# Moving gate products, decayed keys and a square root in an eight-core hybrid decoder step

## The chip, the cores and the metric

One Trainium2 chip, 8 cores. All cores run one program, each on its own part of the prompt and one of the eight new sequences; they exchange nothing. The metric is the device time of the slowest core, in microseconds (us).

## The reference, cut to what matters

One inference step of a one-layer trunk: D = 1024, a prompt of 1024 tokens, and 8 new sequences of 8 tokens with given states, all in float32. Two mixers stand side by side:

```
proj = u @ w_in                                   # q, k, v, g_gla, z_lr, x_rg, g_rg
log_a = log_sigmoid(z_lr @ w_gate + b) / 16       # GLA: S_t = diag(a_t) S_(t-1) + k_t^T v_t,  o_t = q_t S_t
xc = causal_conv(x_rg)                            # RG-LRU
r = sigmoid(xc @ w_a + b_a)                       # block-diagonal, 8 blocks of 64
i = sigmoid(xc @ w_x + b_x)
a = exp(-8 * softplus(-lam) * r)
h_t = a_t * h_(t-1) + sqrt(1 - a_t^2) * i_t * xc_t
y = concat(norm(o) * silu(g_gla), h * gelu(g_rg)) @ w_out
x = LN(alpha * x + y);  x = LN(alpha * x + swiglu(x))
```

The outputs are x of all tokens and the states of both mixers.

## The kernel before, in words

Each core owns 128 tokens of the prompt and one new sequence (8 tokens). It also gets the 896 tokens ahead of its own (PRE, zeros where there are none), since both recurrences need the past: 1032 columns in three chunks of CN = 344.

Stage one, "units": x_rg (tiles 0 to 3) and the keys (tiles 4 and 5) of all columns. A unit is one tile of 128 output columns times one chunk: 8 contraction steps of three products each, because each operand is split into a high and a low part (hi, lo). There are 18 units, 0 to 17. ScalarE makes the high parts (`tile_highs`) and reads a unit out of PSUM (`read`), VectorE makes the low parts (`tile_lows`). Between units TensorE does the gate products of the RG-LRU: `gates(c, j)` for block c of 128 channels (0 to 3) and third j of the columns, four calls each (L563), into PSUM banks 4 and 5 or 6 and 7. ScalarE follows with `rg_tanh(c, j)` (L956, L957), and after the third one with `rg_decays(c)` (a tanh and an exponential, L970, L971). VectorE does `rg_conv(c)`, `rg_decay(c)` (five operations, L1193 to L1200; the fourth signals `room_ready`), and after ScalarE's `rg_root(c)` (a square root, L977, that waits for `room_ready`) `rg_scan(c)`.

Stage two, the GLA state that the core's own tokens start from. VectorE's `decayed_keys(part)` (L1247) multiplies the keys of the 896 past tokens with their decays into kd, in parts cut at KD_CUTS. TensorE turns kd into token rows in four turns, `turn_kd(g)` (L581), of 2, 2, 1 and 2 tiles of 128 tokens (TURNS); turn 0 stands in the middle of unit 17, turn 1 behind it. ScalarE's `kdt_highs(g)` (L964) and VectorE's `kdt_lows(g)` (L1254) split the result. `state_products(t)` then multiplies the turned keys with the raw x of past tile t, for t = 0 to 6: 24 products (L598 to L600), accumulated over t in four banks. It waits for `kdt_lows` of its turn and for `tile_lows` of tile 6 + t. Turn 2 stands behind t = 0, turn 3 behind t = 2, and the gates of the last block behind t = 1, 3 and 5. The sum is M = x^T kd; ScalarE copies each of its four banks to mt as soon as `m_last` says that it is final (L1035), and TensorE multiplies mt with the weights of v (L668), which gives the state.

Stage three, "own": 14 units of the core's own 136 columns (v, q, the two gates; L679), read by ScalarE's `own_reads(n)`, with the attention of the own tokens in between. A PSUM bank is used again every third unit. Then the output projection (L795), a layer norm, gate and up products (L803), down products (L846), and a second layer norm.

Nothing plans the order: each engine runs a list that is written out by hand (the calls at the end of each engine's block), in order, and the lists are tied by semaphores. SP's list issues the loads. The weights come as 44 pieces of 1 MB into 8 slots (L382); some of the first eight slots hold raw tiles until then, so pieces 3 and 4 wait for `m_done`, counted by the state tiles (piece 3 for t = 5, the list being in order), and piece 5 for `m_last`.

The lines that the change touches: KD_CUTS and its assertion; `turn_kd` (the waits for `kd_ready`); the loop over `state_products` (the gates of block 3); ScalarE's list around `rg_root(3)`; `decayed_keys` (its wait for `proj_read`) and VectorE's list from `rg_conv(3)` to `tile_lows(12)`.

Of the kernel before, what the change touches and what calls it, by code (L numbers as in the profile page):

```python
# [29 lines left out]
P = 128  # L30
# [5 lines left out]
PRE = SEQ - OWN  # L36
# [3 lines left out]
CN = T // NCH  # L40
# [67 lines left out]
UNITS = [(t, k) for k in range(NCH) for t in (0, 1)] + [(t, k) for t in range(2, N_WT) for k in range(NCH)]  # L108
# [15 lines left out]
    return [i for i, (c0, c1, k0, k1) in enumerate(parts) if c0 <= c < c1 and k0 <= k < k1][0]  # L124


KD_CUTS = [0, 2 * CN, PRE]
TURNS = [(0, 2), (2, 4), (4, 5), (5, 7)]
assert TURNS[2][1] * P <= KD_CUTS[1]


class Steps:
# [11 lines left out]
def build(nc, xt01, xt2, xn, xo, zw_in, w01_in, wt, stream, par_in, gw_in, wgate_in, state_in,  # L144
          y_out, st_out_d, sp_out, ss_out):
    with ExitStack() as ctx:
# [30 lines left out]
        def sem(name):  # L177
            return ctx.enter_context(nc.semaphore(name))
# [88 lines left out]
        def pa(a, n):  # L267
            return par[:, a:a + n]
# [18 lines left out]
        proj_done, proj_read, lowrank_done, lowrank_read = (  # L287
            sem(n) for n in ("proj_done", "proj_read", "lowrank_done", "lowrank_read"))
        exp_done, soft_ready, cum_ready, ex_ready, kd_ready, be_ready = (
            sem(n) for n in ("exp_done", "soft_ready", "cum_ready", "ex_ready", "kd_ready", "be_ready"))  # L290
# [27 lines left out]
        def tile_slot(n):  # L318
            return RING_TILES.index(n) % RING if n in RING_TILES else RING + COLUMN_TILES.index(n)
# [163 lines left out]
        def _(pe):  # L483
# [83 lines left out]
            def turn_kd(g):  # L567

                if g == 0:
                    pe.wait_ge(ident_made, 1)  # L570
                    pe.wait_ge(kd_ready, 1)
                    pe.wait_ge(gates_read, 2 * NCH + 2)
                if g == 3:
                    pe.wait_ge(kd_ready, 2)
                if g >= 2:
                    pe.wait_ge(kdt_low, g - 1)
                t0, t1_ = TURNS[g]
                for t in range(t0, t1_):
                    for p in range(2):
                        at_ = (t - t0) * 2 * P + p * P  # L580
                        ins = pe.transpose(ps[6 + g % 2][:, at_:at_ + P], kd[:, p, t * P:(t + 1) * P], ident[:, :])  # L581
                ins.then_inc(kd_turned, 1)
# [57 lines left out]
            for t in range(NT - 1):  # L640
                state_products(t, range(4))
                if t == 0:
                    turn_kd(2)
                if t == 2:
                    turn_kd(3)
                if t in (1, 3, 5):
                    gates(3, t // 2)
            state_products(NT - 1, range(4))

# [208 lines left out]
        def _(act):  # L858
# [115 lines left out]
            def rg_root(c):  # L974
                b = c % 2
                act.wait_ge(room_ready, c + 1)
                act.activation(tn[b][:, :], tn[b][:, :], ACT.Sqrt, scale=-1.0).then_inc(root_ready, 1)  # L977
# [60 lines left out]
            def own_reads(n):  # L1038
                act.wait_ge(own_done, n + 1)
                src = ps[n % 3][:, 0:W]  # L1040
                if n < 4:
                    ins = act.activation(v[:, n, :], src, ACT.Copy)
                elif n < 6:
                    ins = act.activation(qk[:, n - 4, :], src, ACT.Copy)
                elif n < 10:
                    ins = act.activation(gr[:, n - 6, :], src, ACT.Copy)
                else:
                    ins = act.activation(sg[:, n - 10, :], src, ACT.Silu)
                ins.then_inc(own_read, 1)
# [4 lines left out]
                act.activation(k2t[s][0:w, :], ps[4][0:w, 0:2 * P], ACT.Copy)  # L1054
                act.activation(vt[s][0:w, :], ps[5][0:w, :], ACT.Copy).then_inc(tok_ready, 1)

            for n in range(2):
                own_reads(n)
            rg_root(3)
            for n in range(2, 7):  # L1060
                own_reads(n)
            to_tokens(0)
            own_reads(7)
# [48 lines left out]
        def _(dve):  # L1112
# [13 lines left out]
            def tile_lows(n):  # L1126
                b = tile_slot(n)
                dve.wait_ge(tile_high, n - 1)
                dve.tensor_tensor(lo[b][:, :, :], raw[b][:, :, :], hi[b][:, :, :].bitcast(F32), ALU.subtract  # L1129
                                  ).then_inc(tile_low, 1)  # L1130
# [42 lines left out]
            def rg_conv(c):  # L1173

                if c >= 2:
                    dve.wait_ge(xc_used, c - 1)
                    dve.wait_ge(gates_done, NCH * (c - 1))
                dve.wait_ge(proj_read, UNITS.index((XR_TILES[c], NCH - 1)) + 1)
                x = xc[c % 2]
                step(dve.tensor_scalar(x[:, :], xr[:, c, 0:XW], cw[:, 0, c:c + 1], par[:, PA_CB + c:PA_CB + c + 1],  # L1180
                                       ALU.mult, ALU.add))
                for j in range(1, 4):
                    ins = dve.scalar_tensor_tensor(out=x[:, :], in0=xr[:, c, j:j + XW], scalar=cw[:, j, c:c + 1], in1=x[:, :],  # L1183
                                                   op0=ALU.mult, op1=ALU.add)
                    if j < 3:
                        step(ins)
                ins.then_inc(conv_ready, 1)

            def rg_decay(c):

                b = c % 2
                dve.wait_ge(decay_ready, c + 1)
                step(dve.scalar_tensor_tensor(out=tn[b][:, :], in0=t1[b][:, :], scalar=1.0, in1=tn[b][:, :],  # L1193
                                              op0=ALU.add, op1=ALU.mult))
                dve.tensor_scalar(t1[b][:, :], tn[b][:, :], -1.0, 1.0, ALU.mult, ALU.add)
                step(dve.scalar_tensor_tensor(out=tn[b][:, :], in0=tn[b][:, :], scalar=2.0, in1=tn[b][:, :],
                                              op0=ALU.subtract, op1=ALU.mult))

                dve.tensor_scalar(tn[b][:, :], tn[b][:, :], 0.0, None, ALU.min).then_inc(room_ready, 1)
                dve.scalar_tensor_tensor(out=t2[b][:, :], in0=t2[b][:, :], scalar=1.0, in1=xc[b][:, :],  # L1200
                                         op0=ALU.add, op1=ALU.mult).then_inc(xc_used, 1)

            def rg_scan(c):
                b = c % 2
                dve.tensor_copy(st_out[:, c, 0:HIST], xr[:, c, SEQ:SEQ + HIST])
                dve.tensor_copy(st_out[:, c, HIST:2 * HIST], xr[:, c, XR_N - HIST:XR_N])
                dve.wait_ge(root_ready, c + 1)
                dve.wait_ge(xc_used, c + 1)
                step(dve.scalar_tensor_tensor(out=t2[b][:, :], in0=t2[b][:, :], scalar=0.5, in1=tn[b][:, :],
                                              op0=ALU.mult, op1=ALU.mult))  # L1210

                dve.tensor_tensor(t1[b][:, 0:SEQ:P], t1[b][:, 0:SEQ:P], pa(PA_KEEP, NT + 1), ALU.mult)
                dve.memset(t1[b][:, H0:H0 + 1], 0.0)
                step(dve.tensor_copy(t2[b][:, H0:H0 + 1], par[:, PA_H0 + c:PA_H0 + c + 1]))
                step(dve.tensor_tensor_scan(hs[:, :], t1[b][:, :], t2[b][:, :], 0.0, ALU.mult, ALU.add))
                dve.tensor_copy(hs_own[:, c, 0:OWN], hs[:, PRE:SEQ])
                dve.tensor_copy(hs_own[:, c, OWN:W], hs[:, S0:S1])
                dve.tensor_copy(st_out[:, c, 2 * HIST:2 * HIST + 1], hs[:, SEQ - 1:SEQ])
                dve.tensor_copy(st_out[:, c, 2 * HIST + 1:2 * HIST + 2], hs[:, S1 - 1:S1]).then_inc(rg_done, 1)
# [21 lines left out]
            def decayed_keys(part):  # L1241
                cols = slice(*KD_CUTS[part:part + 2])
                if part == 0:
                    dve.wait_ge(ex_ready, 1)
                dve.wait_ge(proj_read, len(UNITS) - 1 + part)
                for p in range(2):
                    ins = dve.tensor_tensor(kd[:, p, cols], key[:, p, cols], soft[:, p, cols], ALU.mult)  # L1247
                ins.then_inc(kd_ready, 1)

            def kdt_lows(g):  # L1250
                t = slice(*TURNS[g])
                n = t.stop - t.start
                dve.wait_ge(kdt_high, g + 1)
                dve.tensor_tensor(kdt_l[:, t, :], ps[6 + g % 2][:, 0:n * 2 * P].rearrange("p (t n) -> p t n", t=n),  # L1254
                                  kdt_h[:, t, :].bitcast(F32), ALU.subtract).then_inc(kdt_low, 1)
# [13 lines left out]
            tile_lows(6)  # L1269
            rg_decay(1)  # L1270
            rg_conv(3)
            rg_scan(1)
            decayed_keys(0)
            tile_lows(7)
            kdt_lows(0)
            kdt_lows(1)
            decayed_keys(1)
            tile_lows(8)
            tile_lows(9)
            kdt_lows(2)  # L1280
            tile_lows(10)
            rg_decay(2)
            tile_lows(11)
            kdt_lows(3)
            tile_lows(12)
            rg_scan(2)
            rg_decay(3)
# [253 lines left out]
```

## Time and profile before

| | |
|---|---|
| device time, median of 3 runs | 313.78 us (313.45 to 314.36) |
| the profiled execution's own time | 315.21 us |
| its span, slowest core (core 5) | 313.3 us |
| spans of the eight cores | 308.3 to 313.3 us |
| TensorE busy | 297.6 us (95%) |
| VectorE busy | 137.5 us (44%) |
| ScalarE busy | 121.8 us (39%) |
| GpSimd busy | 15.1 us (5%) |

The span runs from the first to the last instruction of a core in one profiled execution; the execution's own time has the start and the end around it. Times in the views are microseconds from the span's start. PE is TensorE (PEld its weight loads), ACT is ScalarE, DVE is VectorE, SPq is the queue of SyncE that issues DMAs. Products are pipelined: one starts every 0.12 to 0.16 us, and the length of each reaches over the next ones. "L668" is line 668 of the kernel; buffer numbers are left out of names, so mt, ps or kd stand for all their parts. The clock that TensorE was granted is given as a share of full speed.

### The profile page before, as it was taken

Reading aid. Unit: us, or ns where it says so; the run is one execution under the profiler, and the core shown is the slowest. Engines: PE = TensorE matmul, PEld = TensorE weight load, DVE = VectorE, ACT = ScalarE, POOL = GpSimd, SP = SyncE. Lnnn points to the kernel's source line nnn. Section 1 sums busy time; section 2 is a strip of 40 time slices with the busy share of each in tenths; the row PEclk is TensorE's granted clock in tenths of the full one; section 3 lists DMA queues with packets and bytes.
Section 4 is the critical chain, followed back from the end, with each engine's and each line's share of the span. In section 5 each row is a group of like instructions: output and inputs, shape, how many; then the busy total and the mean of one; then the engine's idle time right before and its main releaser. Section 6 shows DMA issues by size and latency. Waiting matters only on the chain.

```text
span 313.3 us, 5516 instructions; the slowest of 8 cores (308.3 to 313.3 us)
## 1 busy us (share of the span) xinstructions
PE 297.6 (95%) x2368; PEld 280.6 (90%) x2368; DVE 137.5 (44%) x266; ACT 121.8 (39%) x212; POOL 15.1 (5%) x37
## 2 busy tenths in 40 slices
PE   7699999999999998999999999999999999999990
PEld 6588888789899997998999999999999999999980
DVE  1573683998997759528512780100000000002115
ACT  3662679996549767311672251000010002000113
POOL 1030000000000000000001330000000000000203
PEclk9689999999999999999899999999999999999996
DMA  6994045204048926999449877999999999950002
GB/s 118 335 307 144 3 92 179 69 0 137 17 129 312 328 89 172 320 323 384 148 149 269 265 255 240 292 274 289 270 290 287 281 293 282 291 180 2 0 2 71
DMA packets 13192, 61.75 MB, mean 197 GB/s; under 512 B 1776, under 2 KB 3696, under 8 KB 7536
## 3 DMA queue, kind: packets, MB, share of 16 engines
q1 hardware_dynamic: 13168, 61.40, 63.1%
q8 instruction: 19, 0.31, 0.4%
q14 instruction: 5, 0.04, 0.0%
HBM read 58.44 MB, written 0.84 MB: 189 GB/s over the span
## 4 chain that ended last, share of the span: by engine, by line
PE 89%; DVE 4%; DMA 3%; ACT 2%; issue 1%; SPq 1%; ACTq 0%; DVEq 0%
PE ps L803 25%; PE ps L846 13%; PE ps L679 9%; PE ps L495 8%; PE ps L496 7%; PE ps L497 7%; PE ps L795 3%; PE ps L563 3%; DMA x<-xt 3%; PE ps L598 2%; PE ps L600 2%; PE ps L599 2%; PE ps L518 1%; PE ps L668 1%; PE ps L543 1%; PE ps L753 1%
## 5 line engine op out<-in xcount | busy, mean ns | idle before, releaser
L803 PE MATMUL ps<-x,slot 128*128 128x136 f32 x672 | 78.1, 279 | 0.4 <-ACT x L1095 0.4
L803 PEld LDWEIGHTS ps<-x,slot 128*128 128x128 f32 x672 | 77.9, 190 | 0.6 <-ACT x L1095 0.6
L495 PE MATMUL ps<-x_hl,hi 128*128 128x344 f32 x144 | 49.6, 345 | 4.1 <-DVE x_hl L1118 4.0
L496 PE MATMUL ps<-x_hl,hi 128*128 128x344 f32 x144 | 47.1, 327 | 0.0
L497 PE MATMUL ps<-x_hl,lo 128*128 128x344 f32 x144 | 46.9, 326 | 0.0
L846 PE MATMUL ps<-hid,slot 128*128 128x136 f32 x352 | 41.3, 279 | 0.0
L846 PEld LDWEIGHTS ps<-hid,slot 128*128 128x128 f32 x352 | 41.0, 190 | 0.0
L495 PEld LDWEIGHTS ps<-x_hl,hi 128*128 128x128 f32 x144 | 28.0, 194 | 11.7 <-DVE x_hl L1118 5.6
L1441 DVE TENSOR_TENSOR hid<-sl,ps 128x136 f32<-128x136 f32 x21 | 6.2, 296 | 68.6 <-PE ps L803 68.2
L1107 ACT ACTIVATE sl<-ps 128x136 f32<-128x136 f32 x21 | 6.0, 284 | 67.4 <-PE ps L803 67.4
L679 PE MATMUL ps<-x_own,slot 128*128 128x136 f32 x224 | 28.9, 291 | 0.0
L679 PEld LDWEIGHTS ps<-x_own,slot 128*128 128x128 f32 x224 | 28.1, 200 | 0.6 <-issue 0.5
L496 PEld LDWEIGHTS ps<-x_hl,hi 128*128 128x128 f32 x144 | 28.1, 195 | 0.2
L497 PEld LDWEIGHTS ps<-x_hl,lo 128*128 128x128 f32 x144 | 28.1, 195 | 0.0
L1087 ACT ACTIVATE sqr<-cen 128x136 f32<-128x136 f32 (+1 forms) x12 | 4.0, 353 | 51.5 <-DVE cen L1384 51.4
L1129 DVE TENSOR_TENSOR lo<-raw,hi 128x1024 fp32r<-128x1024 f32 x11 | 13.3, 1220 | 8.6 <-ACT hi L870 8.6
L598 PE MATMUL ps<-kdt_h,hi 128*128 128x256 f32 x56 | 16.2, 289 | 0.0
L1183 DVE SCALAR_TENSOR_TENSOR xc<-xr,par,xc 128x1036 f32<-128x1036 f32 x12 | 15.6, 1298 | 0.4
L600 PE MATMUL ps<-kdt_h,lo 128*128 128x256 f32 x56 | 15.6, 279 | 0.0
L599 PE MATMUL ps<-kdt_l,hi 128*128 128x256 f32 x56 | 15.6, 279 | 0.0
L1118 DVE TENSOR_TENSOR x_hl<-x,x_hl 128x344 fp32r<-128x344 f32 (+1 forms) x16 | 10.7, 693 | 11.3 <-ACT x_hl L865 11.3
L795 PE MATMUL ps<-y,slot 128*128 128x136 f32 x128 | 15.2, 279 | 0.0
(220 smaller groups left out, 370.0 us busy)
## 6 DMA issues: line engine op xcount, KB each, us to landing
slot<-stream SPq DMA_DIRECT2D x44, 1024.0 KB, 6.0
x<-xt SPq DMA_DIRECT2D x11, 344.0 KB, 8.1
raw<-xn SPq DMA_DIRECT2D x7, 512.0 KB, 5.6
xs<-xc SPq DMA_DIRECT2D x8, 259.0 KB, 3.8
raw<-wt SPq DMA_DIRECT2D x4, 512.0 KB, 6.1
x_own<-xo SPq DMA_DIRECT2D x1, 544.0 KB, 13.1
y_out<-res SPq DMA_DIRECT2D x4, 136.0 KB, 1.8
raw<-w_in SPq DMA_DIRECT2D x4, 128.0 KB, 7.2
```

Source lines behind the costliest of these rows:

```text
L495: pe.matmul(out, high, xh[k][:, c, :], start=(c == 0), stop=False)
L496: pe.matmul(out, high, xl[k][:, c, :], start=False, stop=False)
L497: return pe.matmul(out, low, xh[k][:, c, :], start=False, stop=(c == KC - 1))
L598: pe.matmul(out, hi[b][:, d, :], kdt_h[:, t, :], start=(t == 0 and q == 0), stop=False)
L599: pe.matmul(out, hi[b][:, d, :], kdt_l[:, t, :], start=False, stop=False)
L600: ins = pe.matmul(out, lo[b][:, d, :], kdt_h[:, t, :], start=False, stop=(t == NT - 1 and q == 1))
L679: ins = pe.matmul(ps[n % 3][:, 0:W], weight(n * KC + c), x_own[:, c, :], start=(c == 0), stop=(c == KC - 1))
L795: ins = pe.matmul(ps[WO_BANKS[d % 3]][:, 0:W], weight(B_WO + b), y[:, c, :], start=first, stop=last)
L803: return pe.matmul(ps[2 * m + f % 2][:, 0:W], weight(B_GU + (2 * f + m) * KC + c), x1[:, c, :], start=(c == 0), stop=(c == KC - 1))
L846: ins = pe.matmul(ps[4 + d % 2][:, 0:W], weight(B_DN + b), hid[:, f, :], start=(f == 0), stop=(f == NF - 1))
L1129: dve.tensor_tensor(lo[b][:, :, :], raw[b][:, :, :], hi[b][:, :, :].bitcast(F32), ALU.subtract).then_inc(tile_low, 1)
L1183: ins = dve.scalar_tensor_tensor(out=x[:, :], in0=xr[:, c, j:j + XW], scalar=cw[:, j, c:c + 1], in1=x[:, :], op0=ALU.mult, op1=ALU.add)
```

## The change

It does four things. The gates of block 3 are issued behind state tiles 0, 2 and 4 and no longer behind 1, 3 and 5. `decayed_keys` works in three parts (344, 344 and 208 columns) where it had two (688 and 208); the first part stands ahead of `rg_scan(1)`, the second behind it, and turn 1 waits for the second part. On VectorE `rg_decay(2)` moves ahead of `tile_lows(10)`, and `kdt_lows(3)` ahead of `tile_lows(11)`. On ScalarE `rg_root(3)` moves ahead of the first own reads. No operation on data is added or dropped, apart from the split of the two multiplications into two each.

```diff
-KD_CUTS = [0, 2 * CN, PRE]
+KD_CUTS = [0, CN, 2 * CN, PRE]
 TURNS = [(0, 2), (2, 4), (4, 5), (5, 7)]
-assert TURNS[2][1] * P <= KD_CUTS[1]
+assert TURNS[0][1] * P <= KD_CUTS[1] and TURNS[2][1] * P <= KD_CUTS[2]
...
                     pe.wait_ge(ident_made, 1)
                     pe.wait_ge(kd_ready, 1)
                     pe.wait_ge(gates_read, 2 * NCH + 2)
-                if g == 3:
-                    pe.wait_ge(kd_ready, 2)
+                if g in (1, 3):
+                    pe.wait_ge(kd_ready, g // 2 + 2)
...
                     turn_kd(2)
                 if t == 2:
                     turn_kd(3)
-                if t in (1, 3, 5):
+                if t in (0, 2, 4):
                     gates(3, t // 2)
             state_products(NT - 1, range(4))
...
-            for n in range(2):
-                own_reads(n)
             rg_root(3)
-            for n in range(2, 7):
+            for n in range(7):
                 own_reads(n)
             to_tokens(0)
...
-                dve.wait_ge(proj_read, len(UNITS) - 1 + part)
+                dve.wait_ge(proj_read, len(UNITS) - 2 + part)
...
             tile_lows(6)
             rg_decay(1)
             rg_conv(3)
+            decayed_keys(0)
             rg_scan(1)
-            decayed_keys(0)
+            decayed_keys(1)
             tile_lows(7)
             kdt_lows(0)
             kdt_lows(1)
-            decayed_keys(1)
+            decayed_keys(2)
             tile_lows(8)
             tile_lows(9)
             kdt_lows(2)
+            rg_decay(2)
             tile_lows(10)
-            rg_decay(2)
+            kdt_lows(3)
             tile_lows(11)
-            kdt_lows(3)
             tile_lows(12)
             rg_scan(2)
             rg_decay(3)
```

## Rows read from the trace of the kernel before

**Rows 1.** The head of the page.

```profile
span 313.3 us, 5516 instructions; the slowest of 8 cores (308.3 to 313.3 us)
```

**Rows 2.** Waits, 84 to 130 us: who waited for whom, us in total, times, longest.

```profile
PE ps L668 <- ACT mt L1035: 1.2, 1, 1.2
...
PEld ps L598 <- DVE kdt_l L1254: 0.5, 1, 0.5
...
PE ps L581 <- issue: 0.5, 1, 0.5
```

**Rows 3.** Timeline of TensorE: start, length, line, operation, [idle before, releaser].

```profile
94.72 0.32 PE L497 MATMUL ps<-x_hl,lo 128*128 128x344 f32 x1
95.52 0.63 PE L581 MATMUL ps<-ident,kd 128*128 128x128 f32 x4 [0.48 <-issue]
...
98.22 0.36 PE L598 MATMUL ps<-kdt_h,hi 128*128 128x256 f32 x1
...
117.71 0.28 PE L600 MATMUL ps<-kdt_h,lo 128*128 128x256 f32 x1
117.92 0.51 PE L563 MATMUL ps<-xc,gw 64*64 64x344 f32 x2
...
118.66 0.39 PE L598 MATMUL ps<-kdt_h,hi 128*128 128x256 f32 x1
...
121.47 0.28 PE L600 MATMUL ps<-kdt_h,lo 128*128 128x256 f32 x1
122.98 3.78 PE L668 MATMUL ps<-slot,mt 128*64 128x128 f32 x64 [1.23 <-ACT mt L1035]
126.69 13.24 PE L679 MATMUL ps<-x_own,slot 128*128 128x136 f32 x112
```

**Rows 4.** Timeline of ScalarE, same columns.

```profile
96.78 0.60 ACT L964 ACTIVATE kdt_h<-ps 128x512 fp32r<-128x512 f32 x1
...
112.20 0.55 ACT L956 ACTIVATE t<-ps,pk 128x346 f32<-128x346 f32 x1 [3.00 <-PE ps L563]
...
113.21 1.28 ACT L977 ACT_TABLE_LOAD   x1
...
116.54 1.28 ACT L956 ACT_TABLE_LOAD   x1
118.79 0.55 ACT L956 ACTIVATE t<-ps,pk 128x344 f32<-128x344 f32 x1 [0.97 <-PE ps L563]
...
122.26 2.04 ACT L1035 ACTIVATE mt<-ps 128x512 f32<-128x512 f32 x4
...
131.00 1.28 ACT L977 ACT_TABLE_LOAD   x1
```

**Rows 5.** Timeline of VectorE, same columns.

```profile
93.75 1.66 DVE L1247 TENSOR_TENSOR kd<-key,soft 128x688 f32<-128x688 f32 x2
...
97.42 0.69 DVE L1254 TENSOR_TENSOR kdt_l<-ps,kdt_h 128x512 fp32r<-128x512 f32 x1 [0.87 <-ACT kdt_h L964]
...
99.74 0.65 DVE L1247 TENSOR_TENSOR kd<-key,soft 128x208 f32<-128x208 f32 x2
...
104.61 0.42 DVE L1254 TENSOR_TENSOR kdt_l<-ps,kdt_h 128x256 fp32r<-128x256 f32 x1
...
106.07 1.23 DVE L1193 SCALAR_TENSOR_TENSOR tn<-t,tn 128x1036 f32<-128x1036 f32 x1
...
110.98 1.22 DVE L1129 TENSOR_TENSOR lo<-raw,hi 128x1024 fp32r<-128x1024 f32 x1
```

**Rows 6.** Line 382, 117.9 to 118.2 us: one DMA issue, and issue to landing.

```profile
L382 SPq DMA_DIRECT2D slot<-stream x1: 328/328/328, 118.0 to 118.0; - x1
...
DMA to landing us min/median/max: 7.5/7.5/7.5
```

**Rows 7.** Windows: length, busy PE PEld DVE ACT POOL; PEclk, DMA share, GB/s.

```profile
127.00:163.00 36.00, 36.00 (x301) 34.50 (x300) 15.13 (x43) 15.24 (x28) 0.00 (x0) 0.95 0.78 269
...
154.00:156.00 2.00, 2.00 (x12) 2.00 (x11) 1.31 (x2) 1.90 (x3) 0.00 (x0) 0.52 0.67 279
```

## The prediction

> **What bounds the kernel now.** I read three views in this order. The page's head gives the span, 313.3 us on core 5; the other seven end between 308.3 and 313.3 us, and all eight run one program [rows 1]. TensorE is busy nearly throughout, so an edit that only reorders work can gain only where TensorE stands still. The second view is the list of waits between 84 and 130 us, the stretch that the diff edits. TensorE has three pauses there [rows 2]. The largest, 1.2 us, is ahead of L668 (the first product with mt) and is put down to ScalarE's copy of mt. One of 0.5 us stands ahead of L581, the transposes of kd. A third, 0.5 us of weight loads ahead of L598, is put down to VectorE's kdt_l and overlaps transposes that are still running. The same list on each of the other seven cores shows the 1.2 us and one 0.5 us ahead of L581, so the slowest core is typical here. The third view, the timelines of the engines, tells why.
>
> **The pause at L668.** In what follows p0 to p6 are the seven state tiles of state_products, 24 products each. The gates (3,2) stand between p5 and p6: L563 at 117.92, p6 from 118.66 to its last product at 121.47, then nothing until L668 at 122.98 [rows 3]. ScalarE takes those gates at 118.79, having idled 0.97 us for them, does both tanh and the two decay functions, and reaches the mt copies only at 122.26 [rows 4]. The first copy could have gone once the first quarter of p6 was done, about 118.66 + 5 x 0.12 + 0.28 = 119.5. So ScalarE, held up by late gates, is what the end of this stage waits for.
>
> **The pause at L581.** Within unit 17 the last product ahead of turn 0 starts at 94.72, the transposes only at 95.52 [rows 3]; a product takes its 0.16 us, so 0.64 us are lost. VectorE multiplies 688 columns of kd for both halves at 93.75, 1.66 us, ending at 95.41 [rows 5]. That is the wait.
>
> **The change, part by part.**
>
> Gates one tile forward. gates(3,j) move from behind p1, p3, p5 to behind p0, p2, p4. The four calls of each, their semaphores and their number stay; TensorE does the same work between p0 and the end of p6. One state tile is 121.47 - 118.66 + 0.12 = 2.93 us [rows 3], so the gates (3,2) reach ScalarE at about 118.79 - 2.93 = 115.86. From there to the mt copies ScalarE needs the same 122.26 - 118.79 = 3.47 us [rows 4]: 119.33, before the first quarter of p6 is done. Is ScalarE free at 115.86? The tanh of gates (3,1), at 112.20 now, can start at 109.27; two of them take 1.01 us, to 110.28. Then come a table load, the root of block 2, the hi copy of tile 12 and another load: 113.21 to 117.82 now, 4.61 us [rows 4], so to 114.89. It is free 0.97 us early. In place of 122.26 the copies then follow p6: the last product ends at 121.47 + 0.28 = 121.75, and the fourth copy, a quarter of 2.04 us, near 122.3. L668 needs the fourth quarter of mt only after 24 of its 64 instructions, 24 x (126.69 - 122.98) / 64 = 1.39 us into it [rows 3], so no wait is left there.
> What L668 gains has two ends. Following p6 like another product, it starts 0.12 us after 121.47, at 121.59: a gain of 1.39 us. With the seam that the gates show (117.71 to 117.92, 0.21 us) it starts at 121.68: 1.30 us. I take the middle, **1.35 us**, as its operands differ from both.
> On the table loads the trace and a page can be weighed. Each load row is 1.28 us, and 113.21 is the very end of the tanh before it [rows 4]. The Trainium skill, page "ScalarE: Activation LUTs", section "What ACT_TABLE_LOAD costs", counts a drain of about 1.38 us on top of each load. By that rule two switches cost 2.76 us more, 0.97 of which is free; ScalarE would reach mt at about 121.1, L668 would follow 0.72 us later as now, and the gain would be 1.1 us. The trace shows no such gap, so the sum keeps the rows.
>
> Decayed keys in thirds. The instruction pair of 688 columns (1.66 us) becomes two of 344; with the pair of 208 columns at 0.65 us [rows 5] a column costs 1.01 / 480 = 2.1 ns per pair and the fixed part is 0.21 us, so a pair of 344 takes 0.94 us and VectorE loses 0.2 us. The first third goes ahead of the second scan, so kd's first columns are ready one scan sooner, and the 0.64 us ahead of L581 go. But they come back at p0, which needs kdt_l of the first tiles. VectorE starts that at 97.42, after idling 0.87 us for ScalarE's kdt_h at 96.78, and ends at 98.11 [rows 4, 5]; p0 starts at 98.22 [rows 3]. ScalarE copies kdt_h only after the tanh of gates (2,2), with a table load ahead of them that follows the read of unit 16, none of which is moved. The 0.87 us of VectorE idleness also hides the extra 0.2 us. The pause becomes one ahead of p0: **0**, with 0 and 0.64 us as its ends; I take 0, since the row of kdt_h is nearer to p0 than the transposes are.
>
> VectorE's order behind it. The five operations of rg_decay(2) go ahead of the lows of tile 10, and the kdt_l of the last turn ahead of tile 11. kdt_l of turn 2 ends at 105.03; rg_decay(2) takes 106.07 to 110.98, 4.91 us; a low 1.2 us [rows 5]. Tile 10's low then ends by 105.03 + 4.91 + 1.2 = 111.1. p4 needs it. What stands ahead of p4 on TensorE is the same in both orders, so it starts as now, two tiles ahead of the seam at 117.71 + 0.12: 117.83 - 2 x 2.93 = 111.97. So 0.9 us cover it: **0**. The root of block 2 finds its input by 109.9, the root starting at 111.6. p5 needs the last kdt_l and tile 11's low, due 0.7 and 1.9 us behind it, by 113.0, and starts behind p4 and the gates, at 111.97 + 2.93 + 0.83 = 115.7; tile 12's low follows its hi copy at about 114.8 and p6 starts at 118.7.
>
> Root of block 3. It issues a table load and a root, no DMA. Now it stands behind two own reads at 131.00 [rows 4]; moved ahead, it runs while ScalarE has nothing to read, between mt and the first own unit. TensorE had no idle time in the own stage anyway (36.00 of 36.00 us [rows 7]): **0**. Its input from rg_decay(3) comes 3 us sooner too.
>
> SP's queue. Piece 3 of the weights waits for p5, and p5 now ends one set of gates later, 118.66 - 117.92 = 0.74 us. It goes out at 118.0 and lands 7.5 us later [rows 6], and the pieces after it follow in turn; 126.3 is still ahead of own unit 6, which starts at 126.69 + 6 x 13.24 / 7 = 138.0, or 1.35 us sooner: **0**.
>
> **The sum** is -1.35 - 0 = -1.35 us. For the profiled execution, 315.21 us around a span of 313.3, that is 313.86 us. That execution stands 1.43 us over the median of the shown runs, 313.78; taken from the median, the forecast is 312.4 us. Behind L668 nothing takes the gain back: the own stage has no stall, and its waits all hang on TensorE's own products. What is late next is TensorE itself.
>
> **The rivals.** About 0.3%, or 0.94 us, is what a measurement of this kernel can tell from no change.
> First, no change that can be told. The slowest of eight cores sets the time, and core 5 loses most of 1.8 us in the own stage to a clock at its lower level, 1.2 of 2.4 GHz: 0.95 granted over those 36 us, 0.52 from 154 to 156 us, after small products and transposes [rows 7]. Such stretches weigh more than the gain and need not fall alike in every execution; with one more on the slowest core the net would be +0.45 us, 314.2; a gain cut by half gives 313.1. For it speaks the scatter of the three runs, 0.9 us; against it, that the pause is on all eight cores. Chance 0.19.
> Second, more: the 0.64 us ahead of L581 also reach the end, if ScalarE's kdt_h comes sooner than I reckon. 312.43 - 0.64 = 311.8 us. Against it stand the 0.87 us of VectorE's wait. Chance 0.08.
> Third, slower: p4 waits for the low of tile 10, now queued behind rg_decay(2) on VectorE. Each us beyond the 0.9 us of cover stops TensorE. It decides the sign once VectorE is 0.9 + 1.35 = 2.25 us later than reckoned; at 3.3 us late the kernel takes 314.8 us. For it speaks that in-order queue; against it, that even from today's start at 106.07 the low would end at 112.2, 0.2 us late. Chance 0.04.
>
> **How the numbers follow.** The forecast, -1.3 to -1.4 us, has the remaining 0.69. The range goes from the second rival with the shown runs' lower scatter, 311.8 - 0.4 = 311.4, to a gain cut by half with half their upper scatter, 313.1 + 0.3 = 313.4, which takes in a good part of the first rival. Faster by over 0.3% (below 312.84) are the forecast but for a few hundredths, and the second rival: 0.74. Within 0.3%: 0.22. Slower: 0.04.
>
> **What would show it.** Right: no idle time ahead of L668, which starts within 0.25 us of p6's last product; ScalarE's tanh of the last gates between p4 and p5, its mt copies each behind a quarter of p6; no wait ahead of L581; a wait of about 0.6 us ahead of p0 put down to kdt_l. Wrong: TensorE idle ahead of p4, p5 or p6 or of the gates; mt copies still behind the decay functions; or p0 starting right behind the transposes, which would be the second rival.

## The result and the profile after

Twenty runs of each kernel on one chip gave a median of 312.94 us after the change against 314.98 us before. The ratio is 0.9938, with a 95% interval of 0.9917 to 0.9958: 1.95 us faster. Three executions of each kernel took 336 us or more; the medians include them, the ratio leaves them out. A second comparison, among the experiments below, gave 0.9951 [0.9928, 0.9974], 1.5 us. The profiled execution took 311.64 us, and its slowest core was core 2. First the head of its page, span and busy time of each engine:

```profile
span 309.9 us, 5518 instructions; the slowest of 8 cores (305.6 to 309.9 us)
...
PE 296.1 (96%) x2368; PEld 279.1 (90%) x2368; DVE 137.8 (44%) x268; ACT 122.0 (39%) x212; POOL 15.0 (5%) x37
```

The two instructions more than in [rows 1] are the split of the multiplications. The spans differ by 3.4 us, but this is not yet the gain: two kernels must be compared from a common mark. I take the first call of the gates (2,2), ahead of turn 0; the edits start to act on TensorE behind it. The last stretch is from there to the first own product (L679). On core 5 of before it begins at 126.69 - 36.42 = 90.27, on core 2 of after at 123.38 - 35.29 = 88.09. So 2.2 of the 3.4 us lie ahead of the first place where an edit acts on TensorE. The table holds differences of start times on TensorE, on the slowest core of each profiled execution, in us, worked out before rounding:

| | before | after | difference |
|---|---|---|---|
| gates (2,2) to turn 0 | 5.25 | 4.61 | -0.64 |
| gates (2,2) to p0 | 7.96 | 7.90 | -0.06 |
| p0 to the last product of p6 | 23.25 | 23.53 | +0.28 |
| last product of p6 to L668 | 1.51 | 0.21 | -1.30 |
| L668 to the first own product | 3.71 | 3.65 | -0.06 |
| gates (2,2) to the first own product | 36.42 | 35.29 | -1.14 |

Over the eight cores the last line is 36.39 to 36.54 us in before and 35.25 to 35.29 us in after. **The schedule is 1.1 us shorter, on every core.** The list of waits, 84 to 130 us, has lost its 1.2 us ahead of L668 [rows 2]:

```profile
ACT t L956 <- PE ps L563: 1.2, 2, 1.0
...
PEld ps L598 <- DVE kdt_l L1252: 0.6, 1, 0.6
...
PE ps L598 <- DVE kdt_l L1252: 0.4, 1, 0.4
```

What is left for TensorE is one wait of 0.4 us for kdt_l, ahead of p0. The timeline of TensorE beside [rows 3]:

```profile
92.55 0.32 PE L497 MATMUL ps<-x_hl,lo 128*128 128x344 f32 x1
92.70 0.60 PE L581 MATMUL ps<-ident,kd 128*128 128x128 f32 x4
...
95.03 0.60 PE L581 MATMUL ps<-ident,kd 128*128 128x128 f32 x4
95.99 0.39 PE L598 MATMUL ps<-kdt_h,hi 128*128 128x256 f32 x1 [0.36 <-DVE kdt_l L1252]
...
110.08 0.28 PE L598 MATMUL ps<-kdt_h,hi 128*128 128x256 f32 x1
...
113.05 0.51 PE L563 MATMUL ps<-xc,gw 64*64 64x344 f32 x2
...
116.76 0.28 PE L598 MATMUL ps<-kdt_h,hi 128*128 128x256 f32 x1
...
119.52 0.28 PE L600 MATMUL ps<-kdt_h,lo 128*128 128x256 f32 x1
119.73 3.71 PE L668 MATMUL ps<-slot,mt 128*64 128x128 f32 x64
```

Turn 0 follows its unit at once (92.55, 92.70), and the pause stands ahead of p0, with the releaser that kdt_l is. The last gates are at 113.05, one state tile ahead of the last, and L668 follows the last product of p6 after 0.21 us. ScalarE, beside [rows 4]:

```profile
108.26 1.28 ACT L977 ACT_TABLE_LOAD   x1
109.56 1.07 ACT L977 ACTIVATE tn<-tn 128x1036 f32<-128x1036 f32 x1
110.53 1.05 ACT L870 ACTIVATE hi<-raw 128x1024 fp32r<-128x1024 f32 x1
111.60 1.28 ACT L956 ACT_TABLE_LOAD   x1
113.93 0.55 ACT L956 ACTIVATE t<-ps,pk 128x344 f32<-128x344 f32 x1 [1.04 <-PE ps L563]
...
116.24 1.25 ACT L971 ACTIVATE t<-t,pk 128x1036 f32<-128x1036 f32 x1
117.68 2.76 ACT L1035 ACTIVATE mt<-ps 128x512 f32<-128x512 f32 x4 [0.19 <-PE ps L600]
```

ScalarE waits for the last gates, 1.04 us, and later for TensorE's final products (0.19 us): its four mt copies take 2.76 us where they took 2.04, since each now follows a quarter of p6. The engine that held TensorE up is now held up by it. VectorE, beside [rows 5]:

```profile
87.13 0.94 DVE L1245 TENSOR_TENSOR kd<-key,soft 128x344 f32<-128x344 f32 x2
...
95.25 0.69 DVE L1252 TENSOR_TENSOR kdt_l<-ps,kdt_h 128x512 fp32r<-128x512 f32 x1 [0.82 <-ACT kdt_h L964]
...
102.10 1.23 DVE L1191 SCALAR_TENSOR_TENSOR tn<-t,tn 128x1036 f32<-128x1036 f32 x1
...
107.01 1.22 DVE L1127 TENSOR_TENSOR lo<-raw,hi 128x1024 fp32r<-128x1024 f32 x1
```

The first third of kd is done 4.6 us ahead of turn 0. The low of tile 10, behind rg_decay(2), ends at 108.23, 1.85 us ahead of p4 at 110.08.

Behind the first own product nothing was shortened. The windows of the whole own stage, from its first product to L795, on core 2 and on core 0 (length, busy times, granted clock, DMA share, GB/s), and two microseconds of it on core 2:

```profile
123.38:159.66 36.28, 36.28 (x302) 34.79 (x301) 14.83 (x42) 12.98 (x25) 0.00 (x0) 0.95 0.85 287
...
123.25:157.87 34.62, 34.62 (x302) 33.12 (x301) 14.83 (x42) 12.98 (x25) 0.00 (x0) 1.00 0.89 298
...
151.00:153.00 2.00, 2.00 (x10) 2.00 (x10) 1.00 (x2) 1.35 (x2) 0.00 (x0) 0.50 0.46 184
```

A core takes 34.62 us here at full clock, or 36.28 us where part of the stage is granted the lower of the two levels, 1.2 of 2.4 GHz: 1.66 us more. In the profiled execution of before six of the eight cores had the long stage, in that of after two. The ten profiles show no sign that the edits decide it: with the old order of the gates 6, 2, 2, 3 and 2 cores had it (15 of 40), with the new order 2, 3, 2, 4 and 3 (14 of 40).

### The profile page after: what moved, and what is told of

Read it like the earlier page. It is cut to its first block, busy times and chain, and to the rows that moved or that the text cites. A ratio compares the mean times of both kernels' runs of the same rounds, so it can differ in the third digit from the quotient of the medians.

```text
span 309.9 us, 5518 instructions; the slowest of 8 cores (305.6 to 309.9 us)
## 1 busy us (share of the span) xinstructions
PE 296.1 (96%) x2368; PEld 279.1 (90%) x2368; DVE 137.8 (44%) x268; ACT 122.0 (39%) x212; POOL 15.0 (5%) x37
## 4 chain that ended last, share of the span: by engine, by line
PE 83%; DVE 5%; DMA 4%; SPq 3%; ACT 3%; issue 1%; ACTq 0%; DVEq 0%
PE ps L803 25%; PE ps L846 13%; PE ps L679 9%; PE ps L495 6%; PE ps L496 5%; PE ps L497 5%; DMA x<-xt 4%; PE ps L795 3%; PE ps L563 3%; PE ps L598 2%; PE ps L599 2%; PE ps L600 2%; SPq L338 1%; PE ps L668 1%; PE ps L543 1%; PE ps L753 1%
## 5 line engine op out<-in xcount | busy, mean ns | idle before, releaser
L495 PE MATMUL ps<-x_hl,hi 128*128 128x344 f32 x144 | 48.4, 336 | 3.7 <-DVE x_hl L1116 3.7
L496 PE MATMUL ps<-x_hl,hi 128*128 128x344 f32 x144 | 46.0, 319 | 0.0
L497 PE MATMUL ps<-x_hl,lo 128*128 128x344 f32 x144 | 45.9, 319 | 0.0
L495 PEld LDWEIGHTS ps<-x_hl,hi 128*128 128x128 f32 x144 | 27.0, 188 | 11.2 <-issue 5.2
L679 PE MATMUL ps<-x_own,slot 128*128 128x136 f32 x224 | 28.9, 291 | 0.0
L679 PEld LDWEIGHTS ps<-x_own,slot 128*128 128x128 f32 x224 | 28.1, 200 | 0.6 <-issue 0.5
L496 PEld LDWEIGHTS ps<-x_hl,hi 128*128 128x128 f32 x144 | 27.1, 188 | 0.3
L497 PEld LDWEIGHTS ps<-x_hl,lo 128*128 128x128 f32 x144 | 27.1, 188 | 0.0
L795 PE MATMUL ps<-y,slot 128*128 128x136 f32 x128 | 15.2, 279 | 0.0
L795 PEld LDWEIGHTS ps<-y,slot 128*128 128x128 f32 x128 | 15.0, 190 | 0.0
```

What stands on the lines that cost most here:

```text
L495: pe.matmul(out, high, xh[k][:, c, :], start=(c == 0), stop=False)
L496: pe.matmul(out, high, xl[k][:, c, :], start=False, stop=False)
L497: return pe.matmul(out, low, xh[k][:, c, :], start=False, stop=(c == KC - 1))
L679: ins = pe.matmul(ps[n % 3][:, 0:W], weight(n * KC + c), x_own[:, c, :], start=(c == 0), stop=(c == KC - 1))
L795: ins = pe.matmul(ps[WO_BANKS[d % 3]][:, 0:W], weight(B_WO + b), y[:, c, :], start=first, stop=last)
```

## The experiments

The theories: the gates carry the whole gain, some 1.1 us, and the rest of the first comparison is chance (A); or all of the 2 us is schedule (B); or the moved orders on VectorE and ScalarE carry a part (C); or the thirds do (D). All eight kernels ran against the kernel before, four on one chip and four on another. "Stretch" is the last line of the table above.

| kernel | gates (2,2) to p0 | p0 to last of p6 | last to L668 | stretch | gain of the stretch | measured ratio [interval] |
|---|---|---|---|---|---|---|
| before, again | 7.96 | 23.22 | 1.51 | 36.42 | 0 | 1.0011 [0.9984, 1.0039] |
| after, again | 7.90 | 23.53 | 0.21 | 35.28 | 1.14 | 0.9951 [0.9928, 0.9974] |
| gates alone | 7.96 | 23.43 | 0.21 | 35.24 | 1.18 | 0.9945 [0.9919, 0.997] |
| thirds alone | 7.90 | 23.25 | 1.52 | 36.38 | 0.04 | 1.0013 [0.999, 1.0035] |
| orders alone | 7.97 | 23.23 | 1.51 | 36.41 | 0.01 | 0.9982 [0.9949, 1.0015] |
| thirds, earlier tanh | 7.30 | 23.22 | 1.51 | 35.73 | 0.69 | 0.9968 [0.9937, 0.9998] |
| after, earlier tanh | 7.30 | 23.47 | 0.21 | 34.62 | 1.80 | 0.9914 [0.988, 0.9947] |
| the same, gates ahead of the turn | 7.30 | 23.29 | 0.21 | 34.45 | 1.97 | 0.9927 [0.9898, 0.9956] |

**The kernel before once more**, unchanged.

> The kernel before, once more. It shows how far one execution differs from the next and how many of the eight cores run the own stage in 36.28 us (with a stretch at the lower clock, six cores in the trace of before) and how many in 34.62 us (two). Theory A (the changed kernel gains 1.1 us by its schedule; the other 0.8 us of its measured 2 us is how the lower clock fell): the count is again well over two of eight if the old schedule draws the stretch, or near four of eight if six was chance. From the gates (2,2) to the first own product 36.4 us on every core. Ratio 1.000 within 0.2%.

The ratio is 1.0011, its interval holds 1. This is what a comparison of a kernel with itself gives here.

**The kernel after once more**, unchanged.

> The changed kernel, once more. Theory A: from the gates (2,2) to the first own product 35.28 us again on every core, 1.14 us under before; the count of cores with the long own stage may differ from two of eight, and the ratio lies between 0.9938 and 0.9965. Rival B (all of the 2 us is the schedule): ratio 0.993 to 0.995 whatever that count is.

The ratio is 0.9951. The schedule's 1.14 us of 314 us would be 0.9964, which this interval holds, and the first one (up to 0.9958) just does not. So a repeat draws the size toward the schedule's. It does not rule B out: B asked for 0.993 to 0.995, and 0.9951 stands at that edge.

**The gates alone**, in the kernel before:

```diff
-                if t in (1, 3, 5):
+                if t in (0, 2, 4):
                     gates(3, t // 2)
```

> The gates alone, one state tile forward; nothing else of the change. Theory A: the pause ahead of L668 falls from 1.51 us between starts to about 0.2 us, some 0.2 us comes back at the new seams of the gates, and the stretch from the gates (2,2) to the first own product falls from 36.4 to 35.3 us: all of the schedule's gain. Rival C (the other parts are needed: VectorE's old order makes a tile's lows late for p5 or p6, or the root of block 2 holds ScalarE): over 35.7 us, with a wait ahead of p4, p5, p6 or L668.

The timeline of TensorE, gates alone:

```profile
94.31 0.63 PE L581 MATMUL ps<-ident,kd 128*128 128x128 f32 x4 [0.48 <-issue]
...
97.02 0.36 PE L598 MATMUL ps<-kdt_h,hi 128*128 128x256 f32 x1
...
120.65 3.71 PE L668 MATMUL ps<-slot,mt 128*64 128x128 f32 x64
```

The pause ahead of turn 0 is there as before, that ahead of L668 is gone, and the stretch is as short as after the whole change (35.24 against 35.28). One line of the diff carries the gain. The 0.2 us that was to come back at the new seams of the gates did come back (p0 to the last product of p6 takes 23.43 us), but not at the seams: the ordinary products between them are slower, 0.1190 us from start to start where 0.1180 was measured before.

**The thirds alone**, in the kernel before:

```diff
-KD_CUTS = [0, 2 * CN, PRE]
+KD_CUTS = [0, CN, 2 * CN, PRE]
...
-                if g == 3:
-                    pe.wait_ge(kd_ready, 2)
+                if g in (1, 3):
+                    pe.wait_ge(kd_ready, g // 2 + 2)
...
-                dve.wait_ge(proj_read, len(UNITS) - 1 + part)
+                dve.wait_ge(proj_read, len(UNITS) - 2 + part)
...
+            decayed_keys(0)
             rg_scan(1)
-            decayed_keys(0)
+            decayed_keys(1)
...
-            decayed_keys(1)
+            decayed_keys(2)
```

> The decayed keys in thirds alone, the first ahead of the second scan. Theory A: turn 0 starts 4.6 us behind the gates (2,2) in place of 5.25, and p0 still 7.9 us behind them in place of 7.96, with the pause now ahead of p0; from there on as before, 36.35 us to the first own product, ratio 1.000 within 0.2%. Rival D (the pause ahead of the transposes reaches the end): p0 at 7.3, 35.8 us, ratio 0.998.

The timeline of TensorE, thirds alone:

```profile
94.69 0.60 PE L581 MATMUL ps<-ident,kd 128*128 128x128 f32 x4
...
97.98 0.39 PE L598 MATMUL ps<-kdt_h,hi 128*128 128x256 f32 x1 [0.36 <-DVE kdt_l L1254]
...
122.74 3.78 PE L668 MATMUL ps<-slot,mt 128*64 128x128 f32 x64 [1.24 <-ACT mt L1035]
```

Turn 0 comes 0.64 us sooner (4.61 against 5.25 us behind the gates), and p0 waits for kdt_l and starts where it did: 0.06 us sooner. The pause moved and all but kept its size. The slowest core, whose row stands in the table, is one of two with a stretch of 36.38 us; on the other six the products behind p0 are slower and the stretch is 36.54 to 36.56 us, some 0.13 us longer than before.

**The orders alone**: rg_decay(2) ahead of the low of tile 10, the last kdt_l ahead of that of tile 11, the last root ahead of the own reads.

```diff
-            tile_lows(10)
             rg_decay(2)
-            tile_lows(11)
+            tile_lows(10)
             kdt_lows(3)
+            tile_lows(11)
...
-            for n in range(2):
-                own_reads(n)
             rg_root(3)
-            for n in range(2, 7):
+            for n in range(7):
                 own_reads(n)
```

> VectorE's order (rg_decay(2) ahead of the low of tile 10, the last kdt_l ahead of the low of tile 11) and ScalarE's root of block 3 ahead of the own reads, without the gates and the thirds. Theory A: both lie beside TensorE's work: 36.4 us from the gates (2,2) to the first own product, own stage 34.62 us where the clock stays up, ratio 1.000 within 0.3%. Rival C (these parts carry some of the gain): 36.2 us or less, or an own stage under 34.6.

The stretch is 36.41 us, that of before. The timeline of TensorE still has the wait for mt, and the own stage starts behind it as ever:

```profile
120.35 3.78 PE L668 MATMUL ps<-slot,mt 128*64 128x128 f32 x64 [1.23 <-ACT mt L1035]
124.05 4.21 PE L679 MATMUL ps<-x_own,slot 128*128 128x136 f32 x34
```

**Thirds with an earlier tanh.** If the pause ahead of p0 hangs on ScalarE, which copies kdt_h only behind the tanh of the gates (2,2), then that tanh must go sooner. The timeline of ScalarE in the kernel after shows the place for it: 4.24 us of idle time ahead of the read of unit 16, and behind that read the load, the tanh and kdt_h.

```profile
91.02 0.46 ACT L878 ACTIVATE key<-ps 128x344 f32<-128x344 f32 x1 [4.24 <-PE ps L497]
...
92.44 1.28 ACT L956 ACT_TABLE_LOAD   x1
93.74 0.55 ACT L956 ACTIVATE t<-ps,pk 128x344 f32<-128x344 f32 x1
...
94.61 0.60 ACT L964 ACTIVATE kdt_h<-ps 128x512 fp32r<-128x512 f32 x1
```

In the kernel with the thirds alone:

```diff
             read(15)
+            rg_tanh(2, 2)
             read(16)
             tile_highs(7)
-            rg_tanh(2, 2)
             kdt_highs(0)
```

> The kernel before with the decayed keys in thirds and the tanh of the gates (2,2) ahead of the read of unit 16, and nothing else. Theory A: neither wait is left between unit 16 and p0: p0 7.3 us behind the gates (2,2) in place of 7.96, the pause ahead of L668 as before, the first own product 35.8 us behind them, ratio 0.998. Rival G (a pause of that size comes back ahead of L668, since ScalarE's decay functions end at the same time): p0 early, but 36.4 us to the own product.

```profile
97.05 0.36 PE L598 MATMUL ps<-kdt_h,hi 128*128 128x256 f32 x1
...
121.78 3.77 PE L668 MATMUL ps<-slot,mt 128*64 128x128 f32 x64 [1.23 <-ACT mt L1035]
```

In this timeline of TensorE p0 has no wait any more, and the stretch is 0.69 us shorter than before; the pause at L668 stays. So the thirds are worth their 0.64 us, but only with ScalarE's list changed too. The earlier tanh was not run without the thirds; in before p0 already starts 0.03 us behind the last transpose, so there it has no pause ahead of p0 to remove.

**After, with the earlier tanh**: the same edit in the kernel after.

> The changed kernel with ScalarE's tanh of the gates (2,2) ahead of its read of unit 16, where ScalarE idles 4.2 us; the kdt_h of turn 0 then no longer waits behind a table load and two tanh. Theory A (in the changed kernel the pause sits ahead of p0 and hangs on that kdt_h): p0 comes 7.3 us behind the gates (2,2) in place of 7.90, right behind the last transpose, and the first own product 34.65 us behind them in place of 35.28; ratio to before 0.994 to 0.995. Rival E (kdt_l on VectorE, now behind the low of tile 7, holds p0 instead): p0 still at 7.5 us or later, with a wait on kdt_l.

The timeline of TensorE, then that of ScalarE:

```profile
96.67 0.60 PE L581 MATMUL ps<-ident,kd 128*128 128x128 f32 x4
97.03 0.36 PE L598 MATMUL ps<-kdt_h,hi 128*128 128x256 f32 x1
...
120.71 3.71 PE L668 MATMUL ps<-slot,mt 128*64 128x128 f32 x64
```

```profile
90.61 0.55 ACT L956 ACTIVATE t<-ps,pk 128x344 f32<-128x344 f32 x1 [0.89 <-PE ps L563]
...
92.66 0.46 ACT L878 ACTIVATE key<-ps 128x344 f32<-128x344 f32 x1 [1.06 <-PE ps L497]
...
94.98 0.60 ACT L964 ACTIVATE kdt_h<-ps 128x512 fp32r<-128x512 f32 x1 [0.92 <-PE ps L581]
```

Every wait of ScalarE in these rows is now for TensorE, kdt_h follows the transposes, and both pauses are gone: 34.62 us, 1.80 less than before. The gains of the gates and of the thirds add up.

**The same with the gates ahead of the turn.** In the kernel after, the gates stand behind the transposes of turns 2 and 3. Here they go ahead of them:

```diff
                 state_products(t, range(4))
+                if t in (0, 2, 4):
+                    gates(3, t // 2)
                 if t == 0:
                     turn_kd(2)
                 if t == 2:
                     turn_kd(3)
-                if t in (0, 2, 4):
-                    gates(3, t // 2)
```

> As the kernel with the tanh moved, and the gates of the last block ahead of turns 2 and 3 in place of behind them. Theory A (products follow transposes 0.03 us after the last one starts, and gates only after 0.38 us, so a set of gates behind a turn costs 0.09 us more than one behind products): p0 to the last product of p6 takes 0.1 to 0.2 us less than in that kernel, the first own product 34.5 us behind the gates (2,2). Rival F (the seam from gates to transposes is as long as that from gates to products): no difference within 0.05 us.

The timeline of TensorE:

```profile
99.40 0.51 PE L563 MATMUL ps<-xc,gw 64*64 64x346 f32 x2
...
100.14 0.44 PE L581 MATMUL ps<-ident,kd 128*128 128x128 f32 x2
100.33 0.36 PE L598 MATMUL ps<-kdt_h,hi 128*128 128x256 f32 x1
...
119.91 3.71 PE L668 MATMUL ps<-slot,mt 128*64 128x128 f32 x64
```

p0 to the last product of p6 takes 23.29 us in place of 23.47, and the stretch is the shortest of all, 34.45 us. As whole kernels the last two beat before clearly; their intervals overlap with each other and with that of after, so by total time alone they can't be ranked. Theory A's size came out, but not by its own sum: it reckoned 0.09 us at the seams for a set of gates, and the two sets that moved gave 0.05 us each.

## Why the prediction was right or wrong

**The pause at L668** went, by the mechanism that was forecast: ScalarE free ahead of the last gates by 1.04 us (0.97 was worked out), the tanh of the last gates at 113.93, just as p5 starts (113.79; it was forecast between p4 and p5), mt copies behind the quarters of p6. The size is the seam's end of the bounds: L668 follows after 0.21 us, so 1.30 us, where I took 1.35. The gates alone show the cause.

**The table loads** cost what their rows say. After the load at 111.60 ScalarE even waits 1.04 us. By the rule of the Trainium skill, page "ScalarE: Activation LUTs", section "What ACT_TABLE_LOAD costs", some 1.38 us of drain would come on top of each. No run here shows such a gap: the load at 111.60 starts as the copy ends (110.53 + 1.05 = 111.58), and the root at 109.56 as its load ends (108.26 + 1.28 = 109.54). The measurement decides. The prediction's estimate by that rule also counts one drain twice: the 4.61 us that it took from the rows run from the start of the first load to the end of the second, and would hold a drain between the two already.

**"TensorE does the same work between p0 and the end of p6"** is the step that missed. The number of products is the same, the time is 0.28 us longer. From all gaps between the starts in the trace, summed by kind, only some 0.03 us of it lie where the kinds of product change. The other 0.25 us are ordinary products, all at a granted clock of 1.00: 160 gaps of 0.1196 us on average where 0.1180 was measured before (160 x 0.0016 = 0.26). Two tiles of 24 products with nothing inside show it. p6 of after runs from 116.76 to 119.52 in the timeline above: 2.76 us. In before it is p5 that follows another tile at once, from the row below to 117.71 [rows 3]: 2.71 us.

```profile
115.00 0.28 PE L598 MATMUL ps<-kdt_h,hi 128*128 128x256 f32 x1
```

The prediction took the gates for a block that can be moved at no price, with the products around it running as before. The price was a fifth of the 1.30 us gained at L668. The last experiment got 0.18 us of it back, 0.10 where the kinds change and 0.08 in the products. What picks the slower rhythm stays open: the thirds alone, with the gates where they were, have it on six of their eight cores (23.46 to 23.48 us) and not on the other two (23.25).

**Thirds, orders, root: 0.** The orders alone moved the stretch by 0.01 us. The thirds alone moved it by 0.04 us on two cores and, by the slower rhythm, lengthened it by some 0.13 us on six. The 0.64 us came back ahead of p0, hung on ScalarE's kdt_h, as forecast; the second rival's condition, kdt_h sooner, was then made true by one moved call, and gave 0.69 us alone and 0.66 us beside the gates. The third rival, p4 behind VectorE's queue, had even less ground than reckoned: the cover is 1.85 us, not 0.9.

**The sum.** -1.30 - 0.06 - 0.06 + 0.28 gives the schedule's -1.14 us, as measured from mark to mark, where -1.35 was forecast. The comparisons gave 1.95 and 1.5 us. That the median came so near the forecast, 312.94 against 312.4 us, is in part luck: the kernel before ran 1.2 us slower in the comparison than in the three runs that the forecast starts from (314.98 against 313.78), and the measured gain was 0.6 us larger than forecast. For what exceeds the schedule I have an account, argued and not shown: the slowest of eight cores sets the time, and two things shift it in either kernel. One is the long own stage, 1.66 us, priced at 1.8 us in the first rival. The other is the start of the stretch, which lies anywhere from 85.0 to 90.3 us on the cores of the ten profiles. In the profile of before the slowest core had the latest start of its eight (90.3) and a long own stage. In that of after it started at 88.1, and so late is the latest of its eight; in the other nine profiles the latest starts at 89.1 to 90.3. The first rival was right that such stretches weigh more than the gain, but they did not hide it.

The mean of the eight spans depends on no single core. Against the kernel before on the same chip, and over the same executions as the ratio, it falls by 0.77 us for after, again (standard error 0.17), 1.34 (0.23) for the gates alone, 2.13 (0.22) for after with the earlier tanh and 1.98 (0.17) for the last kernel, where their stretches gained 1.14, 1.18, 1.80 and 1.97. These lie on both sides of what the schedule gained, so nothing beyond the schedule is seen in them. For the first comparison the spans of before are not on record.

## What to carry to other kernels

Where the last consumer of a stage waits for an engine that itself idled for an early input, move that input ahead by the slack that the timeline shows; one line was worth all of the gain here. A pause that is removed only pays if the next thing behind it can come sooner too: follow the chain to the next wait (here kdt_h, on another engine) and move that as well, and the two gains add up. And compare two profiles of a program on eight cores from a common mark, core by core, since the difference of the spans (3.4 us) was three times that of the schedule (1.14).

## What the runs showed of the hardware that was not expected

Equal products of 128x256 run in two rhythms at a granted clock of 1.00, 0.1178 and 0.1200 us from start to start on average (118, 118, 117 ns over and over, or 121, 121, 118). A tile settles into one of them within some ten to fifteen products, and the difference is 2%. Which one was taken goes with the arrangement, though not by it alone: with the gates moved, all eight cores of every kernel averaged 0.1188 to 0.1196 us, while before, run twice, averaged 0.1178 to 0.1180 on 15 of 16 cores; the thirds alone had both kinds among its cores.

The first product behind transposes starts 0.03 us after the last of them and the second 0.20 us later; behind the gates it is 0.38 and 0.22 us. The gates start 0.20 us behind a transpose and 0.21 us behind a product. So what a block of other products costs is found by counting all its edges in the old and in the new place.
